# Eight modulation chunks on GpSimd, four kept as single rows, and a row gather that starts from the first picks

## The chip, the cores and the metric

One core of a Trainium2 chip runs the whole program in one launch. The metric is device time in microseconds of that core. The engines are named as in the profile: PE (TensorE), DVE (VectorE), ACT (ScalarE), POOL (GpSimd), SP (SyncE, which here only issues loads).

## What is computed

Two transformer layers with adaptive modulation over 256 tokens of width 1024 (then further feed-forward and attention layers, which the change does not touch). What matters here:

```python
mod = silu(c) @ ada_w[layer] + ada_b[layer]          # (1, 6*1024) per layer: shift, scale, gate, twice
kv_mod = silu(c) @ kv_ada_w + kv_ada_b               # (1, 2*1024)
# layer 0: mLSTM mixer; then peer_ffn; layer 1: shared k/v, stick-breaking attention; then peer_ffn
h = rmsnorm(x) * (1 + scale) + shift
# peer_ffn, per token and head: 16 best of 128 keys on two sides, 16 best of their 256 sums
expert = picked rows of peer_u / peer_v (16384 x 1024, float32)
act = gelu(einsum('thkd,td->thk', peer_u[expert], h))
x = x + gate * einsum('thk,thkd->td', softmax(best) * act, peer_v[expert])
```

The modulation vectors depend on `c` alone, so their 56 MiB of weights can be read and used at any time before the vector is needed.

## The kernel before

All work is float32, in two token tiles of 128. A list of stages is built in Python, and each engine's program walks through it; engines meet through semaphores. Between two stages that are not marked `soft` there is a barrier: every engine waits for `stage_done` of all four (`enter`, `leave`).

**Weights** come through a ring of six 512 KiB buffers `W`, filled by SP in a fixed order, each when the unit six places earlier has been used. A weight unit is split in two parts for PE: ACT copies the upper part (`upper_part`, line 659) and DVE, or for some units POOL, subtracts to get the lower part (`lower_part`, line 673). At a norm and at a turn, POOL has the first unit of the stage that follows (`split_before`); DVE does the other units only after that one.

**Modulation chunks.** The 28 vectors of 512 outputs (chunks 0 to 11 layer 0, 12 to 23 layer 1, 24 to 27 k/v) need 2 MiB of weights each, four ring units. PE forms the products (`products`, line 993), ACT moves the partial sums, PE adds them and the bias and spreads the result to all partitions (`whole`, line 1005), ACT stores it (`modulated`, line 1955). A stage's `ada` list says which chunks lie in it.

**The stages around the change**, in order: norm (four chunks), the first mixer product, `mixer_in` (four), `mlstm` with eight heads and eight chunks, one for each head, the head norm (two), turn, `ma_w_out`, norm (two), `queries` (eight), `weave`. `queries` computes query vectors and key scores, and DVE then picks experts for the first token tile in two halves (`PICK_FIRST`, lines 2669 to 2733). In `weave` POOL issues 1024 gathers (line 793) of 128 rows each, 512 KiB a gather, into a ring of 16 places, four of which lie in `KVMOD` and `MOD`; DVE forms dots with the u rows (line 2780), PE mixes the v rows (line 1364), and the second token tile's picks and the attention of layer 1 are woven in at fixed places. Windows 0 to 7 are u and v of tile 0, tile 1, then the same for layer 1. A gather may go when the row 16 places earlier has been used (`expert_free`, `mix_free`).

```python
def enter(eng, st):
    if st["n"] and not st.get("soft"):
        eng.wait_ge(stage_done, 4 * groups[st["n"]])
```

## Time and profile before

| | us |
|---|---|
| median of 3 runs | 2937.53 |
| lowest, highest | 2933.68, 2939.81 |
| span of the profiled execution | 2939.4 |
| its own device time | not listed apart from the span |
| PE busy | 2007.3 (68%) |
| DVE busy | 1805.0 (61%) |
| ACT busy | 885.9 (30%) |
| POOL busy | 1025.8 (35%) |
| chain of waits: PE, DMA, DVE, issue, POOL | 46%, 22%, 12%, 10%, 8% |

Busy shares are averages over stages that have different limits, so they tell little alone. The windows view gives the same numbers for a stretch, with the busy share of the 16 DMA engines and the GB/s that they moved. The timeline lists instructions with start and length; in brackets is the idle time before one, and what ended it. The chain of waits follows the last instruction back to what released it, and so on.

### The profile page before, as it was taken

To read this page: it belongs to the slowest core of one execution; us is meant where nothing else is said; L and a number is where in the kernel's file an instruction comes from. 1 tells how busy PE (TensorE), PEld (TensorE's weight loads), DVE (VectorE), ACT (ScalarE), POOL (GpSimd) and SP (SyncE) were. 2 spreads that over 40 slices of the span, in tenths; PEclk is the share of its full clock that TensorE was granted. 3 is DMA by queue.
4 is the path that set the end of the run, shared out by engine and by line. 5 is a ranking of instruction groups with operands and counts; after the bars stand their busy time and mean duration, and the time that the engine had idled before them with its cause. 6 is when DMAs were issued, how large, how long until landed. Compare 5 with 4: busy or idle time off the path is not lost.

```text
span 2939.4 us, 31241 instructions
## 1 busy us (share of the span) xinstructions
PE 2007.3 (68%) x10214; PEld 1326.0 (45%) x10214; DVE 1805.0 (61%) x3268; ACT 885.9 (30%) x1397; POOL 1025.8 (35%) x1078
## 2 busy tenths in 40 slices
PE   7988700455338645468500357998899999998998
PEld 5547300112122212223100014887788878887887
DVE  3555799805791555961689403666666666765765
ACT  4433200001121010311000002555555555564555
POOL 1003277776475574665777672001000000000000
PEclk9999855788758768678855688999899999998999
DMA  7776899999999999999999996665156556542664
GB/s 266 255 289 193 338 409 410 409 409 409 409 409 409 407 405 409 400 358 409 409 409 410 410 409 258 189 186 167 44 179 186 176 164 188 174 152 78 183 190 141
DMA packets 237517, 860.00 MB, mean 293 GB/s; under 512 B 27326, under 2 KB 27812, under 8 KB 237148
## 3 DMA queue, kind: packets, MB, share of 16 engines
q0 software_dynamic: 147456, 536.94, 46.0%
q1 hardware_dynamic: 87840, 318.81, 32.7%
q10 hardware_dynamic: 2108, 2.86, 0.3%
q8 instruction: 57, 0.93, 0.1%
q14 instruction: 56, 0.46, 0.0%
HBM read 857.43 MB, written 1.05 MB: 292 GB/s over the span
## 4 chain that ended last, share of the span: by engine, by line
PE 46%; DMA 22%; DVE 12%; issue 10%; POOL 8%; ACT 2%; DVEq 1%; ACTq 0%; SPq 0%; POOLq 0%
PE ps L1605 11%; PE ps L1618 7%; DMA sb_arena<-in_peer_v,sb_arena 7%; POOL sb_arena L793 6%; DVE sb_arena L2780 6%; PE ps L1607 6%; DMA sb_arena<-in_peer_u,sb_arena 6%; DMA sb_mod<-in_peer_v,sb_arena 5%; PE ps L901 5%; PE ps L1364 3%; PE ps L1134 2%; DMA sb_w<-in_ada_w 2%; PE ps L1310 2%; PE ps L993 1%; DMA sb_kvmod<-in_peer_u,sb_arena 1%
## 5 line engine op out<-in xcount | busy, mean ns | idle before, releaser
L673 DVE TENSOR_TENSOR sb_w_lo<-sb_w,sb_w_hi 128x1024 fp32r<-128x1024 f32 (+2 forms) x386 | 455.9, 1212 | 202.4 <-ACT sb_w_hi L659 202.2
L1605 PE MATMUL ps<-sb_xT,sb_w_hi 128*128 128x512 f32 x1408 | 501.8, 399 | 0.0
L2780 DVE CUSTOM_DVE_ANT_0 sb_arena<-sb_arena,ps 128x1024 f32<-128x1024 f32 x384 | 457.5, 1218 | 69.7 <-DMA sb_arena<-in_peer_u,sb_arena 46.5
L659 ACT ACTIVATE sb_w_hi<-sb_w 128x1024 fp32r<-128x1024 f32 (+2 forms) x397 | 398.9, 1040 | 180.6 <-DMA sb_w<-in_ffn 92.4
L793 POOL DMA_INDIRECT sb_arena<-in_peer_u,sb_arena x384 | 361.5, 941 | 216.7 <-DVE sb_arena L2780 87.5
L793 POOL DMA_INDIRECT sb_arena<-in_peer_v,sb_arena x384 | 369.1, 961 | 174.7 <-issue 101.5
L1607 PE MATMUL ps<-sb_xT,sb_w_lo 128*128 128x256 f32 x1408 | 395.6, 281 | 0.0
L1364 PE MATMUL ps<-sb_arena 128*32 128x512 f32 x1536 | 247.3, 775 | 179.3 <-DMA sb_arena<-in_peer_v,sb_arena 176.6
L1605 PEld LDWEIGHTS ps<-sb_xT,sb_w_hi 128*128 128x128 f32 x1408 | 265.2, 188 | 65.0 <-issue 0.5
L1607 PEld LDWEIGHTS ps<-sb_xT,sb_w_lo 128*128 128x128 f32 x1408 | 266.5, 189 | 3.1
L1354 PE MATMUL ps<-sb_ident,sb_arena 128*128 128x128 f32 x4 | 1.9, 474 | 328.0 <-DVE sb_arena L2790 328.0
L1364 PEld LDWEIGHTS ps<-sb_arena 128*32 128x32 f32 x1536 | 55.1, 129 | 366.0 <-issue 363.0
L804 POOL TENSOR_TENSOR sb_arena<-sb_arena,sb_rs 128x512 f32<-128x512 f32 (+1 forms) x4 | 6.9, 1740 | 553.6 <-DVEq L2948 553.6
L1397 PE MATMUL ps<-sb_w,sb_w_hi_whole 128*128 128x512 f32 x384 | 181.0, 616 | 23.4 <-DMA sb_w<-in_sb_w_q 8.8
L1618 PE MATMUL ps<-sb_w_hi,sb_arena_r 128*128 128x512 f32 x672 | 194.8, 391 | 0.0
L1364 PE MATMUL ps<-sb_kvmod,sb_arena 128*32 128x512 f32 x256 | 94.3, 875 | 87.9 <-DMA sb_mod<-in_peer_v,sb_arena 87.9
L1354 PEld LDWEIGHTS ps<-sb_ident,sb_arena 128*128 128x128 f32 x4 | 0.7, 181 | 328.9 <-DVE sb_arena L2790 328.9
L1397 PEld LDWEIGHTS ps<-sb_w,sb_w_hi_whole 128*128 128x128 f32 x384 | 70.9, 194 | 134.4 <-issue 94.2
L1618 PEld LDWEIGHTS ps<-sb_w_hi,sb_arena_r 128*128 128x128 f32 x672 | 120.1, 188 | 24.6
L901 PE MATMUL ps<-sb_w_hi,sb_xT 128*128 128x512 f32 (+1 forms) x384 | 121.9, 396 | 2.3 <-DVE sb_xT L2545 2.3
L673 POOL TENSOR_TENSOR sb_w_lo<-sb_w,sb_w_hi 128x1024 fp32r<-128x1024 f32 x11 | 26.7, 2445 | 254.5 <-ACT sb_w_hi L659 254.3
L993 PE MATMUL ps<-sb_w,sb_ccol 128*32 128x512 f32 x448 | 88.6, 668 | 28.3 <-DMA sb_w<-in_ada_w 17.8
(457 smaller groups left out, 3463.2 us busy)
## 6 DMA issues: line engine op xcount, KB each, us to landing
sb_w<-in_ffn SPq DMA_DIRECT2D x264, 512.0 KB, 3.5
sb_w<-in_ada_w SPq DMA_DIRECT2D x112, 512.0 KB, 6.1
sb_w<-in_peer_w_q SPq DMA_DIRECT2D x48, 512.0 KB, 8.2
sb_w<-in_kv_w SPq DMA_DIRECT2D x32, 512.0 KB, 9.1
sb_w<-in_fox_w_in SPq DMA_DIRECT2D x24, 512.0 KB, 3.2
sb_w<-in_ma_w_vo SPq DMA_DIRECT2D x16, 512.0 KB, 6.0
sb_w<-in_sb_w_q SPq DMA_DIRECT2D x16, 512.0 KB, 13.3
sb_w<-in_sb_w_out SPq DMA_DIRECT2D x16, 512.0 KB, 13.3
```

The costliest lines, as they stand in the source:

```text
L659: nc.scalar.activation(columns_of(st, q, WH[:, pos % RING, :]), columns_of(st, q, W[:, pos % RING, :]), ACT.Copy).then_inc(hi_ready, 1)
L673: e.tensor_tensor(lo, w, hi.bitcast(F32), ALU.subtract).then_inc(lo_ready, 1)
L793: pool.indirect_dma_start(row_at(r), None, d[("peer_v" if kind else "peer_u") + str(layer)], bass.IndirectOffsetOnAxis(ap=(LISTED if kind ...
L901: ins = mm(PS[:, st["pairs"][q % PAIRS][t], 0:width], lhs(a, 2 * u + k, t), w[b][:, k, :], start=u + k + n == 0, stop=u == per - 1 and k = ...
L993: ins = mm(PS[32 * g:32 * g + 32, bank, :], ccol[:, kk:kk + 1].to_broadcast([P, 32]), w[:, k, :], start=kk < 4, stop=kk >= 4)
L1134: ins = mm(PS[:, pair + t, :], XT[a][:, xt + 2 * u + k, t * P:(t + 1) * P], w[b][:, k, :], start=u + k + n == 0, stop=u == kc // 2 - 1 and ...
L1364: ins = mm(PS[32 * g:32 * g + 32, c, :], WIDE[:, k, g, :], row_at(w * PSLOTS + TICK * k + g)[:, c * TW:(c + 1) * TW], start=k == 0, stop=k ...
L1397: ins = mm(PS[:, 5 + cols % 3, :], x[:, 2 * u + k, :], W[:, units % RING, k * TW:(k + 1) * TW], start=u + k == 0, stop=u == 3 and k == 1)
L1605: mm(PS[:, bank, :].rearrange("p (x s) -> p x s", x=2), w[0][:, k, :], XTB[:, k, :, :], start=k == 0, stop=k == KD - 1, skip_group_check=True)
L1607: ins = mm(PS[:, bank, 0:S], w[1][:, k, :], XT[0][:, k, :], start=False, stop=k == KD - 1, skip_group_check=True)
L1618: ins = mm(PS[:, 4 + 2 * t + half, :], f_hidden[x][:, f % 2, t * P:(t + 1) * P], w[c][:, half * TW:(half + 1) * TW], start=False, stop=Fal ...
L2780: v.tensor_tensor_reduce(out=x, in0=x, in1=PS[:, 0:2, :].rearrange("p a b -> p (a b)"), scale=1.0, scalar=0.0, op0=ALU.mult, op1=ALU.add, ...
```

## The change

- Chunks 24 to 27 and 12 to 15 are computed on POOL (`background`), which loads their weights itself, in two buffers of its own (`BACK_SLOT`): six after the first norm, two after the turn. A unit is two multiplications by a column of `silu(c)` and one or two additions, 128x512 each; the sum over partitions is left to PE, which has matrix products with ones in `weave`.
- Chunks 18 to 21 move to `mlstm` and the head norm. Since `MOD` is still in use there, each is kept as one row (`KEPT_ROWS`, in the tile `warm`) and spread later, in `weave`. `mlstm` has six chunks in place of eight, `queries` two in place of eight.
- `weave` is soft: there is no barrier ahead of it. The first gather waits for the first half's picks, the 65th for the second half's. DVE's first dots wait for nothing but their rows; ACT puts the first tile in PSUM within `queries`, and issues the small gain loads there.
- POOL takes no part in barriers any more.
- DVE's first picks wait for all eight background chunks (`back_ready`), whose buffers lie where the picks' results go.

```diff
+        BACKGROUND = (24, 25, 26, 27, 12, 13, 14, 15)
+        EARLY_CHUNKS = 6
+        KEPT = (18, 19, 20, 21)
+        BACK_SLOT = [part(16384 + 1024 * n, 2, TW) for n in range(2)]
+        BACK_TMP = own_column[:, :, :].rearrange("p a b -> p (a b)")
...
-        stage("mlstm", ada=(8, 9, 10, 11, 12, 13, 14, 15))
-        headnorm(MH, MV, (m_h, "ma_hnorm_g", 1.0), times=m_o, ada=(26, 27))
+        stage("mlstm", ada=(8, 9, 10, 11, 18, 19))
+        headnorm(MH, MV, (m_h, "ma_hnorm_g", 1.0), times=m_o, ada=(20, 21))
...
-        stage("queries", weights="peer_w_q0", ada=(18, 19, 20, 21, 24, 25, 22, 23), soft=True)
+        stage("queries", weights="peer_w_q0", ada=(22, 23), soft=True)
...
-        stage("weave", loads=loads * NT, gain=len(gains))
+        stage("weave", loads=loads * NT, gain=len(gains), soft=True)
...
-                eng.wait_ge(stage_done, 4 * groups[st["n"]])
+                eng.wait_ge(stage_done, 3 * groups[st["n"]])
...
+            def background(first, end):
+
+                def load(n):
+
+                    c, u = BACKGROUND[n // 4], n % 4
+                    pool.dma_start(BACK_SLOT[n % 2], d["ada_w1"][4 * (c - 12) + u].rearrange("p (k n) -> p k n", n=TW)
+                                   ).then_inc(back_loaded[n % 2], 16)
+
+                for n in range(4 * first, 4 * first + 2):
+                    load(n)
+                for n in range(4 * first, 4 * end):
+                    total = modulation(BACKGROUND[n // 4])[0]
+                    pool.wait_ge(back_loaded[n % 2], 16 * (n // 2 + 1))
+                    for k in range(2):
+                        kk = n % 4 * 2 + k
+                        pool.tensor_scalar(BACK_TMP[:, k * TW:(k + 1) * TW] if kk else total, BACK_SLOT[n % 2][:, k, :],
+                                           ccol[:, kk:kk + 1], None, ALU.mult)
+                    pool.drain()
+                    if n + 2 < 4 * end:
+                        load(n + 2)
+                    for k in range(2):
+                        if n % 4 + k:
+                            pool.tensor_tensor(total, total, BACK_TMP[:, k * TW:(k + 1) * TW], ALU.add)
+                            pool.drain()
+                    if n % 4 == 3:
+                        pool.sem_inc(SEM["back_ready"], 1)
...
-                    if kind == 0 and w and n in ((0,) if w == 2 else (0, PSLOTS // 2)):
+                    if kind == 0 and n in ((0,) if w == 2 else (0, PSLOTS // 2)):
 
-                        claim("picked", at(st, "picked", {2: 1, 4: 2, 6: 4}[w] + (n > 0)))
+                        claim("picked", at(st, "picked", {0: -1, 2: 1, 4: 2, 6: 4}[w] + (n > 0)))
...
             for st in STAGES:
-                enter(pool, st)
...
-                leave(pool, st)
+                if st["n"] == 0:
+                    pool.wait_ge(SEM["h_ready"], at(st, "h_ready", NT))
+                    pool.wait_ge(SEM["cond_ready"], 1)
+                    background(0, EARLY_CHUNKS)
+                elif st["kind"] == "turn":
+                    background(EARLY_CHUNKS, len(BACKGROUND))
...
+                tile_in_psum(0)
                 f(GATE0, mod(5), ACT.Copy)
                 act.drain()
-                modulations(st, 0, 6)
+                gains_in()
+                modulations(st)
                 top_exp(1)
-                modulations(st, 6)
...
                 dve.wait_ge(SEM["score_out0"], at(st, "score_out0", 1))
+                dve.wait_ge(SEM["back_ready"], len(BACKGROUND))
                 dve.drain()
```

POOL's order of instructions, from the first norm to the norm ahead of `queries`, before (each row is one instruction, with what it waits for; line 673 is the split of a weight unit):

```order
L673 TENSOR_TENSOR sb_w_lo<-sb_w,sb_w_hi 128x1024 [waits hi_ready]
L673 TENSOR_TENSOR sb_w_lo<-sb_w,sb_w_hi 128x1024 [waits stage_done,hi_ready]
L673 TENSOR_TENSOR sb_w_lo<-sb_w,sb_w_hi 128x1024 [waits hi_ready,stage_done]
L673 TENSOR_TENSOR sb_w_lo<-sb_w,sb_w_hi 128x1024 [waits hi_ready,lo_ready]
L673 TENSOR_TENSOR sb_w_lo<-sb_w,sb_w_hi 128x1024 [waits hi_ready] x5
```

and in the changed kernel, from the first of these (the split is now line 683, line 799 multiplies, line 806 adds):

```order
L683 TENSOR_TENSOR sb_w_lo<-sb_w,sb_w_hi 128x1024 [waits hi_ready]
L789 DMA sb_arena<-in_ada_w 128x1024 [waits cond_ready,h_ready]
L789 DMA sb_arena<-in_ada_w 128x1024
L799 TENSOR_SCALAR sb_kvmod<-sb_arena,sb_ccol 128x512 [waits back_loaded0]
L799 TENSOR_SCALAR sb_own_column<-sb_arena,sb_ccol 128x512
L789 DMA sb_arena<-in_ada_w 128x1024
L806 TENSOR_TENSOR sb_kvmod<-sb_kvmod,sb_own_column 128x512
L799 TENSOR_SCALAR sb_own_column<-sb_arena,sb_ccol 128x512 [waits back_loaded1]
L799 TENSOR_SCALAR sb_own_column<-sb_arena,sb_ccol 128x512
L789 DMA sb_arena<-in_ada_w 128x1024
L806 TENSOR_TENSOR sb_kvmod<-sb_kvmod,sb_own_column 128x512 x2
```

Twenty-four such units stand between the first split and the second one, and eight more between the second and the third, which is the first unit of `queries`.

POOL at the start of the gather, before:

```order
L823 TENSOR_TENSOR sb_arena_r<-sb_arena,sb_arena_r 128x256 [waits turned_taken0] x4
L793 DMA sb_arena<-in_peer_u,sb_arena 128x1024 [waits stage_done]
L793 DMA sb_arena<-in_peer_u,sb_arena 128x1024 x11
L793 DMA sb_kvmod<-in_peer_u,sb_arena 128x1024 [waits gains_turned]
L793 DMA sb_kvmod<-in_peer_u,sb_arena 128x1024
```

and changed:

```order
L871 TENSOR_TENSOR sb_arena_r<-sb_arena,sb_arena_r 128x256 [waits turned_taken0] x4
L778 MEMSET sb_own_column 128x1024
L780 AFFINE_SELECT sb_own_column<-sb_own_column 128x1024
L841 DMA sb_arena<-in_peer_u,sb_arena 128x1024 [waits late_scored,picked]
L841 DMA sb_arena<-in_peer_u,sb_arena 128x1024 x11
L841 DMA sb_kvmod<-in_peer_u,sb_arena 128x1024 [waits gains_turned]
```

The first gather hangs on the picks and on the late scores instead of on the barrier, and the two instructions that make `own_column` have come here from the start of the program.

## Rows read from the trace of the kernel before

**Rows 1.** Windows: us in stretch, each engine's busy us (instructions), PE clock, DMA share, GB/s

```profile
38.00:63.00 25.00, 23.49 (x196) 23.49 (x196) 13.37 (x16) 10.79 (x14) 0.42 (x1) 1.00 0.50 147
63.00:131.00 68.00, 62.97 (x313) 43.52 (x312) 38.27 (x69) 34.13 (x49) 0.00 (x0) 1.00 0.78 263
131.00:185.00 54.00, 50.50 (x243) 21.34 (x242) 24.48 (x88) 14.21 (x27) 0.00 (x0) 0.94 0.85 308
202.00:246.00 44.00, 34.42 (x155) 23.25 (x153) 23.69 (x29) 16.57 (x27) 4.09 (x2) 0.92 0.61 206
312.00:342.00 30.00, 27.31 (x109) 4.80 (x100) 28.04 (x115) 7.20 (x13) 0.00 (x0) 1.00 0.99 388
355.00:490.00 135.00, 4.15 (x35) 3.83 (x35) 128.51 (x212) 4.38 (x23) 101.59 (x109) 0.50 1.03 409
...
1200.00:1300.00 100.00, 50.41 (x209) 28.28 (x210) 88.14 (x140) 30.98 (x33) 63.40 (x69) 0.66 0.95 367
1600.00:1800.00 200.00, 82.85 (x485) 18.30 (x489) 47.81 (x74) 4.63 (x6) 138.59 (x148) 0.74 1.03 409
```

**Rows 2.** Timeline of DVE, from the end of the first half's picks to the first dots

```profile
311.61 0.23 DVE L2733 TENSOR_TENSOR sb_arena<-sb_arena 128x64 f32<-128x64 f32 x1
322.31 1.22 DVE L2695 TENSOR_TENSOR sb_arena<-sb_arena 128x1024 f32<-128x1024 f32 x1
...
341.92 0.23 DVE L2733 TENSOR_TENSOR sb_arena<-sb_arena 128x64 f32<-128x64 f32 x1
355.21 1.22 DVE L2780 CUSTOM_DVE_ANT_0 sb_arena<-sb_arena,ps 128x1024 f32<-128x1024 f32 x1 [13.07 <-ACT ps L2015]
356.36 1.21 DVE L2780 CUSTOM_DVE_ANT_0 sb_arena<-sb_arena,ps 128x1024 f32<-128x1024 f32 x1
```

**Rows 3.** Timeline of POOL: three splits and the first gather (start us, us, what)

```profile
35.55 2.87 POOL L673 TENSOR_TENSOR sb_w_lo<-sb_w,sb_w_hi 128x1024 fp32r<-128x1024 f32 x1 [26.96 <-ACT sb_w_hi L659]
202.07 2.37 POOL L673 TENSOR_TENSOR sb_w_lo<-sb_w,sb_w_hi 128x1024 fp32r<-128x1024 f32 x1 [163.65 <-ACT sb_w_hi L659]
244.28 2.36 POOL L673 TENSOR_TENSOR sb_w_lo<-sb_w,sb_w_hi 128x1024 fp32r<-128x1024 f32 x1 [39.84 <-ACT sb_w_hi L659]
...
347.50 1.12 POOL L793 DMA_INDIRECT sb_arena<-in_peer_u,sb_arena  x1 [48.43 <-ACTq L485]
```

**Rows 4.** Chain of waits in order of time, 340 to 400 us (start us, us, what)

```profile
364.14 6.15 DMA sb_kvmod<-in_peer_u,sb_arena
```

**Rows 5.** Timeline of the SyncE queue: issues of modulation units

```profile
119.84 68.72 SPq L694 DMA_DIRECT2D sb_w<-in_ada_w  x40
...
283.22 54.09 SPq L694 DMA_DIRECT2D sb_w<-in_ada_w  x32
```

**Rows 6.** Timeline of DVE and PE, end of the head norm and its turn

```profile
196.17 2.36 DVE L2614 TENSOR_TENSOR sb_arena<-sb_arena 128x1024 f32<-128x1024 f32 x2
...
200.77 1.97 PE L1118 MATMUL ps<-sb_ident,sb_arena 128*128 128x128 f32 x16 [0.72 <-ACTq L485]
```

**Rows 7.** Chain of waits, whole span: first products of the queries stage

```profile
247.19 27.55 PE ps L1310 x216
```

**Rows 8.** Groups of POOL by form: count, busy us, mean ns

```profile
L793 POOL DMA_INDIRECT sb_arena<-in_peer_u,sb_arena x384 | 361.5, 941 | 216.7 <-DVE sb_arena L2780 87.5 <-issue 79.6 <-ACTq L485 48.4
...
L767 POOL TENSOR_SCALAR_AFFINE_SELECT sb_own_column<-sb_own_column 128x1024 f32<-128x1024 f32 x1 | 1.3, 1265 | 0.2 <-issue 0.2
L738 POOL MEMSET sb_zrow<- 128x512 f32 x1 | 0.5, 518 | 0.0
```

**Rows 9.** One line of POOL, L804: ns min/median/max

```profile
L804 POOL TENSOR_TENSOR sb_arena<-sb_arena,sb_rs x4: 1128/1905/2024, 2044.2 to 2605.6; 128x512 f32<-128x512 f32 x2, 128x1024 f32<-128x1024 f32 x2
```

**Rows 10.** Groups of DVE by form, 38 to 185 us

```profile
L673 DVE TENSOR_TENSOR sb_w_lo<-sb_w,sb_w_hi 128x1024 fp32r<-128x1024 f32 x25 | 30.2, 1222 | 28.0 <-ACT sb_w_hi L659 27.9
```

**Rows 11.** Timeline of POOL and of DVE, both at work on SBUF

```profile
287.79 4.77 POOL L673 TENSOR_TENSOR sb_w_lo<-sb_w,sb_w_hi 128x1024 fp32r<-128x1024 f32 x2
...
290.20 3.44 DVE L2695 TENSOR_TENSOR sb_arena<-sb_arena 128x1024 f32<-128x1024 f32 x1
```

More of the change, by code:

```diff
@@ L792, in weave @@
                         claim("gains_turned", 1)
+                    if r == 2 * PSLOTS:
+                        claim("row_spread", len(KEPT))
+                        pool.memset(warm[:, :].bitcast(F32), 1.0)
+                        pool.drain().then_inc(consts_ready, 1)
                     pool.indirect_dma_start(
@@ L925, in prep @@
                 if st["woven"]:
+                    pe.wait_ge(consts_ready, 3)
                     keep_warm(8)
@@ L1277, in mlstm @@
                        ).then_inc(SEM["pv_ready"], 1)
-                whole(st, MH - 1)
             def queries(st):
@@ L1325, in queries @@
                 key_products(1, 0, 4)
-                key_products(1, 8, 6)
-                for n in range(1, 8):
+                key_products(1, 8, 6).then_inc(SEM["late_scored"], 1)
+                for n in range(1, len(st["ada"])):
                     products(st, n)
                     whole(st, n - 1)
-                whole(st, 7)
+                whole(st, len(st["ada"]) - 1)
             def weave(st):
@@ L1882, in mlstm, with tile_in_psum, gains_in @@
                     f(m_w[:, h % 2, :], m_w[:, h % 2, :], ACT.Exp).then_inc(SEM["exp_ready"], 1)
-                    part_of(st, h)
-                    if 0 < h:
+                    if h < len(st["ada"]):
+                        part_of(st, h)
+                    if 0 < h <= len(st["ada"]):
                         modulated(st, h - 1)
-                modulated(st, MH - 1)
+            def tile_in_psum(t):
+                for c in range(2):
+                    ins = f(PS[:, c, :], H[:, t, c * TW:(c + 1) * TW], ACT.Copy)
+                ins.then_inc(SEM["h_in_psum"], 1)
+            def gains_in():
+                row = 0
+                for name, n in column_gains:
+                    act.dma_start(w_gains[row:row + n, :], d[name].rearrange("(k p) -> k p", p=P)
+                                  ).then_inc(gains_loaded, 16)
+                    row += n
+                for name in ("k_norm_g", "sb_q_norm_g"):
+                    for c in range(2):
+                        act.dma_start(w_gains[row:row + 1, c * SD:(c + 1) * SD], d[name].unsqueeze(0)
+                                      ).then_inc(gains_loaded, 16)
+                    row += 1
+                for name, n in WOVEN_GAINS:
+                    act.dma_start(w_gains[row:row + n, :], d[name].rearrange("(k p) -> k p", p=P)
+                                  ).then_inc(gains_loaded, 16)
+                    row += n
+                row_of_bias = row
+                for row, name in enumerate(("fox_g_qn", "fox_g_kn", "mla_g_qn", "mla_g_kn")):
+                    act.dma_start(w_head_gains[row:row + 1, :], d[name][0:64].unsqueeze(0)).then_inc(gains_loaded, 16)
+                for name, first in (("ada_b1", D), ("kv_ada_b", D), ("ada_b1", 0), ("kv_ada_b", 0)):
+                    act.dma_start(w_gains[row_of_bias:row_of_bias + KD, :],
+                                  d[name][first:first + D].rearrange("(k p) -> k p", p=P)).then_inc(gains_loaded, 16)
+                    row_of_bias += KD
             def queries(st):
@@ L1952, in modulated @@
                 pairs = spare_banks(st)
-                dst, is_scale = modulation(st["ada"][n])
+                c = st["ada"][n]
+                dst, is_scale = modulation(c)
+                rows = slice(0, P)
+                if c in KEPT:
+                    rows = slice(32 * KEPT.index(c), 32 * KEPT.index(c) + 1)
+                    dst = KEPT_ROWS[rows, :]
                 act.wait_ge(SEM["whole_ready"], at(st, "whole_ready", n + 1))
-                f(dst, PS[:, pairs[n % len(pairs)][1], :], ACT.Copy, bias=1.0 if is_scale else 0.0
+                f(dst, PS[rows, pairs[n % len(pairs)][1], :], ACT.Copy, bias=1.0 if is_scale else 0.0
                   ).then_inc(SEM["whole_taken"], 1)
@@ L2011, in gather @@
                             act.wait_ge(SEM["normed"], 4)
-                        if w:
-                            act.wait_ge(SEM["mix_taken"], w // 2)
-                        for c in range(2):
-                            ins = f(PS[:, c, :], H[:, t, c * TW:(c + 1) * TW], ACT.Copy)
-                        ins.then_inc(SEM["h_in_psum"], 1)
+                        act.wait_ge(SEM["mix_taken"], w // 2)
+                        tile_in_psum(t)
                     if kind and k == 0:
```

87 lines of the change are left out of this document (49 added, 38 removed).

## The prediction

> **What bounds the kernel now.** I read the windows first. From 355 us on, the DMA engines are booked to 1.03 and move 409 GB/s, and so they do at 1800 us; only 1200 to 1300 us falls to 367 GB/s, where DVE is busy 88 of 100 us [rows 1]. A gather is 524288 bytes, so at 409 GB/s one row costs 1.28 us. DVE's dots follow each other at 1.15 us [rows 2]: faster than the rows come, so DVE waits for them. The 1024 gathers are one long transfer-bound stretch, and what moves its start moves the end of the program by as much; behind it the stages are as before. The question is when the transfers start, and what state the 16-place ring is in when DVE begins.
>
> Then the timeline of DVE. The first half's picks end at 311.8 us, the second half's at 342.15; the first dot starts only at 355.2, after 13.07 us idle [rows 2]. POOL issues the first gather at 347.5 [rows 3]. Between 312 and 342 the DMA engines are at 0.99 [rows 1], but with modulation weights: SP issues 32 such units, the last of them at about 337 us [rows 5]. Ahead of that DMA has room: 0.50, 0.78, 0.85 and 0.61 in the four stretches from 38 to 246 us [rows 1], and POOL is almost idle there. That is the room which the change uses.
>
> **The gain at the start of the gather.** Before, row 13 of window 0 lands at 364.14 + 6.15 = 370.3 us [rows 4]; at 1.28 a row, row 16 lands at 374.1. After, let d be the shift of the queries stage. The first gather is issued at 311.8 + d, one follows each 1.24 us (the mean of 0.94 [rows 8] and a gap of 0.30), and after 20 us the ring is full, 10 us before the second half's picks end at 342.15 + d. DVE then starts at once, its rows and the tile in PSUM being there; row 16 is issued behind the first dot at about 343.6 + d. It lands some 5 us later (6.15 with a queue ahead of it, less here), at 348.6 + d. Against 374.1 that is 25.5 us - d. DVE has to keep up: its dot 127 would be done at 342.2 + 128 x 1.15 = 489.4, and row 127 lands at 348.6 + 111 x 1.28 = 490.7, so it just does. The two chunks left in queries, the small gain loads on ACT, the 32 products with ones on PE and the making of own_column (1.3 us and a memset [rows 8]) lie under the 30 us of the second half's picks: nothing, and a few us if they did not, since rows 12 to 15 wait for them and DVE reaches these only some 14 us into the dots. Without barriers for POOL nothing else is freed. The kept rows are spread in window 0, where PE is busy 4 of 135 us [rows 1]: nothing.
>
> **What POOL's work costs: d.** PE starts the queries products at 247.19 [rows 7], 0.55 us after POOL's split of 244.28 + 2.36 [rows 3]. That split now stands behind 32 background units, and DVE's splits and PE stand behind it. So d is POOL's lateness there.
>
> One chunk is 8 multiplications, 7 additions, 4 issues and 11 drains. An addition is 1.13 us (the shortest 128x512 with two inputs [rows 9]). A multiplication has no row: below is a memset of this size, 0.52, above the addition, 1.13; I take 0.63, half of the 128x1024 select, the nearest with one input [rows 8]. An issue is 1.24 as for a gather, a drain 0.2 (the gap before the select). Sum: 5.0 + 7.9 + 5.0 + 2.2 = 20.1 us, 5.0 a unit.
>
> To this comes the port. A DVE subtraction of 1.22 us took 3.44 when started at 290.2, beside two POOL subtractions from 287.79 to 292.56: it was done about 1.1 us after these; and POOL's split at 35.55 took 2.87 where its others take 2.37 [rows 2, 3, 11]. So each waits out the other's instruction. DVE is busy 76 us between 38 and 185 us [rows 1], of which 30.2 are the splits [rows 10]; with the convolution and the masks I put what collides at a third of the time. A unit has 3.75 POOL instructions on SBUF; each meets a DVE instruction with a chance of a third and waits half to all of 1.2 us: 0.8 to 1.5 us a unit. I take 0.9, near the lower end, since DVE works in bursts with gaps. **T = 5.9 us a unit**, with bounds 4.8 (memset price, no waits) and 7.5.
>
> The Trainium skill, SBUF — State Buffer, "SBUF: two separate sides", states this as an exclusive lock held for the full instruction, the loser fully blocked. If all 76 us of DVE work were to block POOL, the 24 early units would take 120 + 76 us, T = 8.2, and by the formula below the kernel would be slower; rows give this no more than its chance among the rivals, because most DVE instructions there read PSUM or are short.
>
> The first split ends at 38.4; two issues and a landing put the first multiplication at 44, and 24 units end at 44 + 141.6 = 186 us. The split at the turn is needed at 202. So the early batch is covered by the mixer stages, up to T = 6.5.
>
> The turn itself: mlstm has 8 units fewer. SP issued 40 units in 68.7 us, 1.72 us each [rows 5]: at most 13.8 us saved, at least nothing, or some us lost, because POOL now takes 0.5 MB each 5.9 us, 89 GB/s, from engines at 0.85. The heads' own work and the head norm on DVE until 198.5, then PE at 200.8 [rows 6], hold most of it. I take 2 us saved.
>
> The split at the turn then ends at 202.4, the first late multiplication is at 208, 8 units less the two issues that fall away take 47.2 - 2.5 = 44.7, to 252.8; the split 2.4, PE 0.55 later: 255.7. **d = 8.5 us.** The wait of DVE's picks for all chunks (278 us before) ends 25 us ahead of them: nothing.
>
> **Sum.** -25.5 + 8.5 = -17 us. The span of 2939.4 would be 2922; it stands 1.9 us over the median of 2937.5, inside the runs' spread, so for the median I give **2920.5**. By the bounds: T = 4.8 gives d = 0 and with the whole saving at the mixer d = -6: 2906 to 2912. Above T = 6.5 both batches count, PE starts at 52.6 + 32 T, and d = 32 T - 194.6: at 7.5 it is 45, 20 us slower.
>
> **Rivals.**
> 1. *POOL has time for all of it* (d from -6 to +2): 2906 to 2914. For it, SP's saved units; against it, eight units must fit between 208 and 242. 0.15.
> 2. *POOL is the new bound, and the kernel slower.* The place is the split at the turn, then the one of queries; the price 32 us for each us of T; it decides from T = 6.9 (d = 25.5). This needs the multiplication as dear as an addition (+1.0) and the waits for the port at their upper end, or about that. A typical case, T = 7.3, gives d = 39 and 2951. 0.14, and another 0.04 for the edge about zero.
> 3. *The main stream is stretched*: POOL's loads and port waits slow mixer_in and mlstm, where DMA was at 0.78 and PE waits for splits, by 8 to 15 us, and the turn comes late although POOL is early. Gain 2 to 9: 2929 to 2936. 0.12.
> 4. *The early gather gains nothing beyond the barrier*: the ring does not fill, because a wait for gains or late scores holds it or the kv loads come between; then only the 13 us of idle time on DVE go, less d: 2933. 0.05.
>
> The Trainium skill, GPSIMD Engine Reference, "Elementwise — side-by-side cycle accounting", puts a tight loop at 1.8 cycles an element, 769 ns for 512. With it the estimate for T would be 6.2 and d 11, some 2923; no run here shows it yet.
>
> **How the numbers follow.** The forecast has 0.50, with T from 5.0 to 6.6, that is 2911 to 2928. A change under 0.2%, 6 us, can't be told from none in this kernel. Faster: the forecast, rival 1, and half of 3 and 4: 0.73. Same: the rest of 3 and 4 and the edge of 2: 0.13. Slower: 0.14. The range holds the forecast, all of 1 but its best case, 3, 4 and the edge of 2: 2908 to 2943, about 0.85; its own range is the 2911 to 2928 above.
>
> **What would show it.** In the profile after: POOL's multiplications at 0.63 and additions at 1.13 to 1.3; the early batch done near 186 us, ahead of the turn; the split for queries at about 253, and PE's queries products from 256; DVE's first dot directly behind the picks, at about 351, with no idle time; 16 gathers out before that, then a gap, then 409 GB/s. I am wrong if the early batch ends after the turn's transposes, if the queries products start at 247 or earlier, if the first dot waits for a row, or if the stretch of 409 GB/s has holes that it had not before, apart from 1200 to 1300 us.

## The result, and the profile after the change

The changed kernel took 3044.49 us (median of 4 runs, 3037.34 to 3048.97) against 2938.67 for the kernel before beside it, a ratio of 1.0363 (95% interval 1.0349 to 1.0376). The forecast was 2920.5, the range ended at 2943, and slower had 0.14. In the runs below, one execution of no_drains_wide (3054.32 us) was in a slower state of the chip and is left out of its row. The span of the profiled execution is 3041.8, against 2939.4: 102.4 us more.

The page shows where to look. First GpSimd's busy time, then TensorE's line of the output projection, which now waits for a split of GpSimd, and the multiplication of the background work:

```profile
PE 1988.6 (65%) x10110; PEld 1329.1 (44%) x10110; DVE 1820.1 (60%) x3268; ACT 886.4 (29%) x1418; POOL 1230.3 (40%) x1231
...
L954 PE MATMUL ps<-sb_w_hi,sb_xT 128*128 128x512 f32 (+1 forms) x384 | 122.7, 398 | 81.5 <-POOL sb_w_lo L683 81.5
...
L799 POOL TENSOR_SCALAR sb_own_column<-sb_arena,sb_ccol 128x512 f32<-128x512 f32 x56 | 96.8, 1737 | 27.3 <-issue 27.3
```

The groups of POOL by form have the additions, with more of the same idle time:

```profile
L806 POOL TENSOR_TENSOR sb_kvmod<-sb_kvmod,sb_own_column 128x512 f32<-128x512 f32 x28 | 37.6, 1343 | 42.5 <-issue 42.1
L806 POOL TENSOR_TENSOR sb_mod<-sb_mod,sb_own_column 128x512 f32<-128x512 f32 x28 | 36.1, 1291 | 23.5 <-issue 22.1
```

The "issue" entries ahead of these instructions, 27.3 + 42.1 + 22.1 = 91.5 us, are idle time with no releaser that the profile can name. The timeline of POOL in the changed kernel shows what it is like (start us, us, what; in brackets the idle time ahead of it). An issue of the early batch and the two additions behind it; one whole unit with a load; the last unit of that batch, in which no load is issued any more, with the split behind it; and the split behind the late batch:

```profile
68.46 0.59 POOL L789 DMA_DIRECT2D sb_arena<-in_ada_w  x1 [0.56 <-issue]
69.07 1.39 POOL L806 TENSOR_TENSOR sb_kvmod<-sb_kvmod,sb_own_column 128x512 f32<-128x512 f32 x1
75.69 1.26 POOL L806 TENSOR_TENSOR sb_kvmod<-sb_kvmod,sb_own_column 128x512 f32<-128x512 f32 x1 [5.23 <-issue]
...
209.29 1.27 POOL L806 TENSOR_TENSOR sb_kvmod<-sb_kvmod,sb_own_column 128x512 f32<-128x512 f32 x1 [2.21 <-issue]
210.73 3.10 POOL L799 TENSOR_SCALAR sb_own_column<-sb_arena,sb_ccol 128x512 f32<-128x512 f32 x2 [0.17 <-issue]
214.38 0.58 POOL L789 DMA_DIRECT2D sb_arena<-in_ada_w  x1 [0.55 <-issue]
214.99 1.27 POOL L806 TENSOR_TENSOR sb_kvmod<-sb_kvmod,sb_own_column 128x512 f32<-128x512 f32 x1
218.45 1.26 POOL L806 TENSOR_TENSOR sb_kvmod<-sb_kvmod,sb_own_column 128x512 f32<-128x512 f32 x1 [2.19 <-issue]
...
278.31 3.10 POOL L799 TENSOR_SCALAR sb_own_column<-sb_arena,sb_ccol 128x512 f32<-128x512 f32 x2 [0.17 <-issue]
281.56 2.66 POOL L806 TENSOR_TENSOR sb_mod<-sb_mod,sb_own_column 128x512 f32<-128x512 f32 x2
284.40 2.34 POOL L683 TENSOR_TENSOR sb_w_lo<-sb_w,sb_w_hi 128x1024 fp32r<-128x1024 f32 x1 [0.18 <-issue]
...
363.74 2.34 POOL L683 TENSOR_TENSOR sb_w_lo<-sb_w,sb_w_hi 128x1024 fp32r<-128x1024 f32 x1 [0.18 <-issue]
```

A unit with no load takes 6.1 us (278.31 to 284.40), one with a load 9.2 here (209.29 to 218.45) and up to 13.2 earlier (between the issues at 124.92 and 138.16). The difference is almost all one idle stretch, always at the first drain behind the load (`pool.drain()`, which is there to hold the next instruction until the ones before it are done). Of the 14 loads issued from 48.7 to 190.4 us, the instruction behind that drain starts 4.1 to 8.0 us after the issue (48.71 to 53.34 the first, 167.57 to 175.60 the longest). The same line's transfers (one line of POOL, L789, 43 to 200 us: their duration, and the time to landing):

```profile
L789 POOL DMA_DIRECT2D sb_arena<-in_ada_w x14: 580/585/592, 48.7 to 190.4; - x14
...
DMA to landing us min/median/max: 4.0/5.2/7.9
```

The two ranges are the same, and so are the single loads: in each of the 14, the instruction starts 0.1 to 0.5 us after that load's own landing (issued at 68.46, landed after 6.7 us, next addition at 75.69). The drain seems to wait until the load has landed. The split of [rows 3] at 202.07 thus comes at 284.40 and that of 244.28 at 363.74; the queries products of [rows 7] start at 366.22 instead of 247.19, **119 us late**.

The gather begins as foreseen: twelve rows from 431.96 on (the end of the first half's picks, 311.8 before, plus 120), four more from 453.24 on, when the gains are done, and DVE's first dot of [rows 2] at 461.17, without the 13.07 us of idle time. But there is a second stop, which was in no step of the prediction. Timeline of POOL at row 128 of the gather in the changed kernel, then windows there (as in rows 1):

```profile
766.60 0.93 POOL L841 DMA_INDIRECT sb_mod<-in_peer_v,sb_arena  x1 [0.30 <-issue]
767.53 0.54 POOL L839 MEMSET sb_warm<- 128x512 f32 x1
782.16 0.94 POOL L841 DMA_INDIRECT sb_arena<-in_peer_u,sb_arena  x1 [14.09 <-issue]
```

```profile
768.00:772.00 4.00, 3.08 (x16) 0.73 (x16) 0.00 (x0) 0.00 (x0) 0.07 (x1) 0.64 1.03 410
772.00:776.00 4.00, 2.32 (x20) 0.50 (x16) 0.00 (x0) 0.00 (x0) 0.00 (x0) 0.93 0.74 294
776.00:780.00 4.00, 0.97 (x8) 0.46 (x12) 0.00 (x0) 0.00 (x0) 0.00 (x0) 0.92 0.05 20
780.00:784.00 4.00, 2.38 (x12) 0.27 (x4) 1.43 (x2) 0.26 (x1) 1.53 (x2) 0.65 0.06 11
```

The refill of the warm tile is followed by a drain; GpSimd issues nothing for 14 us, the DMA engines run empty (share 0.05), and the stretch 700 to 900 us moves 387 GB/s where it moved 409 before.

### The profile page after: what moved, and what is told of

The parts are those of the page before. It is cut to its first block, busy times and chain, and to the rows that moved or that the text cites. A ratio compares the mean times of both kernels' runs of the same rounds, so it can differ in the third digit from the quotient of the medians.

```text
span 3041.8 us, 31232 instructions
## 1 busy us (share of the span) xinstructions
PE 1988.6 (65%) x10110; PEld 1329.1 (44%) x10110; DVE 1820.1 (60%) x3268; ACT 886.4 (29%) x1418; POOL 1230.3 (40%) x1231
## 4 chain that ended last, share of the span: by engine, by line
PE 37%; DVE 15%; DMA 15%; issue 15%; POOL 10%; POOLq 5%; ACT 1%; DVEq 1%; ACTq 0%
PE ps L1669 11%; DVE sb_arena L2870 7%; PE ps L1682 7%; DMA sb_arena<-in_peer_u,sb_arena 6%; PE ps L1671 5%; POOL sb_arena L841 5%; DMA sb_arena<-in_peer_v,sb_arena 4%; DMA sb_mod<-in_peer_v,sb_arena 4%; PE ps L954 4%; POOLq L807 2%; PE ps L1428 2%; POOLq L801 2%; PE ps L1188 2%; POOL sb_own_column L799 2%; PE ps L1461 1%
## 5 line engine op out<-in xcount | busy, mean ns | idle before, releaser
L1428 PE MATMUL ps<-sb_arena 128*32 128x512 f32 x1536 | 257.1, 801 | 197.6 <-DMA sb_arena<-in_peer_v,sb_arena 194.8
L1671 PEld LDWEIGHTS ps<-sb_xT,sb_w_lo 128*128 128x128 f32 x1408 | 266.4, 189 | 3.1
L1428 PE MATMUL ps<-sb_kvmod,sb_arena 128*32 128x512 f32 x256 | 81.9, 770 | 72.7 <-DMA sb_mod<-in_peer_v,sb_arena 72.7
L954 PEld LDWEIGHTS ps<-sb_w_hi,sb_xT 128*128 128x128 f32 x384 | 75.5, 197 | 95.3 <-issue 81.8
L799 POOL TENSOR_SCALAR sb_own_column<-sb_arena,sb_ccol 128x512 f32<-128x512 f32 x56 | 96.8, 1737 | 27.3 <-issue 27.3
```

The costliest lines, as they stand in the source:

```text
L799: pool.tensor_scalar(BACK_TMP[:, k * TW:(k + 1) * TW] if kk else total, BACK_SLOT[n % 2][:, k, :], ccol[:, kk:kk + 1], None, ALU.mult)
L954: ins = mm(PS[:, st["pairs"][q % PAIRS][t], 0:width], lhs(a, 2 * u + k, t), w[b][:, k, :], start=u + k + n == 0, stop=u == per - 1 and k = ...
L1428: ins = mm(PS[32 * g:32 * g + 32, c, :], WIDE[:, k, g, :], row_at(w * PSLOTS + TICK * k + g)[:, c * TW:(c + 1) * TW], start=k == 0, stop=k ...
L1671: ins = mm(PS[:, bank, 0:S], w[1][:, k, :], XT[0][:, k, :], start=False, stop=k == KD - 1, skip_group_check=True)
```

## The experiments

Spans and medians are in us; ratios are to the kernel before, run beside each. No_loads, the three without background work, loads_only, mults_only and adds_only leave work out and serve as probes only. "Products" is the start of the queries products, 247.19 before.

| kernel | split at the turn | products | span | median | ratio to before (95%) |
|---|---|---|---|---|---|
| changed | 284.4 | 366.2 | 3041.8 | 3044.5 | 1.0363 (1.0349 to 1.0376) |
| own_sem | 217.5 | 281.2 | 2956.4 | 2958.3 | 1.0068 (1.0051 to 1.0085) |
| no_loads | 210.9 | 268.0 | 2944.8 | 2944.0 | 1.0021 (1.0011 to 1.0030) |
| no_background | 191.0 | 237.6 | 2914.3 | 2915.3 | 0.9924 (0.9907 to 0.9940) |
| no_bg_both | 192.8 | 239.4 | 2933.3 | 2934.8 | 0.9984 (0.9975 to 0.9994) |
| no_bg_no_drain | 194.6 | 240.9 | 2908.0 | 2904.4 | 0.9887 (0.9870 to 0.9903) |
| no_drains | 215.7 | 279.6 | 2949.4 | 2952.4 | 1.0055 (1.0038 to 1.0072) |
| no_drains_wide | 251.2 | 305.0 | 2973.6 | 2975.2 | 1.0129 (1.0108 to 1.0150) |
| seven | 250.4 | 297.0 | 2963.3 | 2968.6 | 1.0109 (1.0092 to 1.0126) |
| loads_only | 198.4 | 245.0 | 2911.2 | 2910.9 | 0.9908 (0.9887 to 0.9930) |
| mults_only | 202.9 | 254.2 | 2922.5 | 2923.7 | 0.9948 (0.9933 to 0.9964) |
| adds_only | 207.9 | 254.4 | 2922.8 | 2925.6 | 0.9961 (0.9945 to 0.9976) |
| four | 210.3 | 255.7 | 2954.9 | 2957.1 | 1.0064 (1.0044 to 1.0084) |
| before_drain | 200.2 | 246.6 | 2943.5 | 2946.0 | 1.0037 (1.0025 to 1.0050) |
| six_one | 219.7 | 266.4 | 2935.9 | 2933.0 | 0.9985 (0.9975 to 0.9994) |
| five_one | 214.7 | 264.3 | 2931.8 | 2932.1 | 0.9984 (0.9974 to 0.9993) |

### Is it the drain? own_sem, no_loads

```diff
-                    pool.drain()
+                    pool.wait_ge(back_step, back_steps[0])
```

(each multiplication and addition counts up `back_step`.)

> In GpSimd's background work each drain is replaced: every multiplication and addition counts up a semaphore of its own, and GpSimd waits for that count before the next dependent instruction. Data, order, loads and instructions are otherwise those of the changed kernel. Theory A (a drain behind a load that GpSimd itself has issued waits until that load has landed, so loads and computing take turns): the idle time of 2.0 to 6.1 us behind the first addition goes, a unit takes 6.2 to 6.8 us instead of 10, the early batch is done near 200 us instead of 284, the queries products start at 256 to 275 instead of 366, and the time is 2925 to 2945 instead of 3044. Rival B (the DMA issue itself, or a lock of the port beside DVE, holds GpSimd for that time, whatever it waits with): a unit stays near 10 us, and the time within 10 us of 3044.

The time is 2958.3 and the products start at 281.2: B is refuted, and A held in direction, though its figures were too low (13 us in time, 6 in the products, and a unit at 7.1 instead of 6.2 to 6.8). POOL's timeline in own_sem, early in the mixer:

```profile
58.86 3.11 POOL L810 TENSOR_SCALAR sb_own_column<-sb_arena,sb_ccol 128x512 f32<-128x512 f32 x2
62.26 0.59 POOL L791 DMA_DIRECT2D sb_arena<-in_ada_w  x1 [0.30 <-POOL sb_own_column L810]
62.88 2.68 POOL L817 TENSOR_TENSOR sb_kvmod<-sb_kvmod,sb_own_column 128x512 f32<-128x512 f32 x2
65.65 3.96 POOL L810 TENSOR_SCALAR sb_own_column<-sb_arena,sb_ccol 128x512 f32<-128x512 f32 x2
69.91 0.58 POOL L791 DMA_DIRECT2D sb_arena<-in_ada_w  x1 [0.30 <-POOL sb_own_column L810]
```

The additions follow the issue at once; this unit is 6.8 us (58.86 to 65.65), and the early batch, from 43.02 to 214.1 (the split at the turn starts at 217.50 after 3.42 idle), has 7.1 a unit instead of 10.0. The same order, data, loads and arithmetic, with another way to wait, gives back 86 us.

> Leaves out 30 of the 32 loads of the background work, 15 MiB of modulation weights (the first two units' weights are used for all); the drains, the 64 multiplications and the 56 additions stay. Theory A (the drain waits for the own load): without loads no gap is left, a unit takes 6.2 to 6.8 us, the early batch is done at 195 to 205 us, and since SP's transfers have the DMA engines to themselves, the time is 2915 to 2935. Rival B (the arithmetic with port waits is what takes 10 us): the early batch still ends after 260 us and the time is over 3010. Rival C (half and half): between.

No gap is left here either, with the drains in place: it takes a load and a drain together. But the time is 9 us over A's range. The early batch ends at 198.2, within A's figures, yet the turn itself comes only at 210.9 (the split waits 12.68 us for ACT): the main stream is late by itself, which the runs on DVE below take up.

### What does the early gather give? no_background, no_bg_both, no_bg_no_drain

```diff
-                for n in range(4 * first, 4 * first + 2):
+                for c in BACKGROUND[first:end]:
+                    pool.memset(modulation(c)[0], 0.0)
```

> Leaves out all of the background work, loads and arithmetic of 8 of the 28 modulation chunks (they are set to zero). The lateness d of the queries stage is then nothing or below, and what is left is the gain of the early gather alone. By the prediction this is 25.5 us, and up to 6 more from the shorter mixer: 2907 to 2914. From where the changed kernel's weave ended (span +102 at a lateness of 119), 16.6 us: 2918 to 2924. If the early gather gains nothing but the idle 13 us of DVE: 2925 to 2928. A time over 2933 would say that something else than GpSimd's lateness costs.

> As no_background (8 of 28 modulation chunks left out and set to zero), and GpSimd's first gather waits for both halves' picks instead of the first half's. Against no_background this takes away the head start of the ring, and leaves the removed barrier and the shorter stages. If the head start is what gains, this is 10 to 15 us slower than no_background, and its first dot waits for a row as before the change. If the bound is elsewhere in the weave (DVE's dots at its start), the two are within 4 us.

> As no_background (8 of 28 modulation chunks left out and set to zero), and at row 128 of the gather, where GpSimd refills the warm tile, the drain goes: the memset itself counts up the semaphore. Theory A (a drain waits for all gathers that GpSimd has issued: 13.6 us without an issue there, and the DMA engines at 0.05 to 0.2): the hole goes, the stretch 500 to 700 us is at 409 GB/s instead of 388, and the time is 9 to 13 us below the 2915.3 of no_background: 2902 to 2906. Rival (the hole is only moved, or caught up in the stage after): within 3 us of 2915.

No_background took 23 us less than before, its products being 9.6 us early; no_bg_both, without the head start of the ring, is 19.5 us slower, more than expected. Its first dot waits for a row, the other's doesn't. DVE's first dot in no_bg_both, then in no_background:

```profile
339.62 1.22 DVE L2857 CUSTOM_DVE_ANT_0 sb_arena<-sb_arena,ps 128x1024 f32<-128x1024 f32 x1 [5.55 <-DMA sb_arena<-in_peer_u,sb_arena]
```

```profile
332.54 1.22 DVE L2857 CUSTOM_DVE_ANT_0 sb_arena<-sb_arena,ps 128x1024 f32<-128x1024 f32 x1 [0.23 <-issue]
```

No_bg_no_drain changes one line of no_background:

```diff
-                        pool.memset(warm[:, :].bitcast(F32), 1.0)
-                        pool.drain().then_inc(consts_ready, 1)
+                        pool.memset(warm[:, :].bitcast(F32), 1.0).then_inc(consts_ready, 1)
```

That is 11 us less again (2904.4), the stretch 500 to 700 us is back at 409 GB/s from 388, and the next row is issued 0.16 us behind the memset.

### The same drain in the kernel before: before_drain

```diff
+                    if r == 2 * PSLOTS:
+                        pool.drain()
```

> The kernel before, with a single drain on GpSimd ahead of row 128 of the gather and nothing else. Theory A (the drain waits for all of GpSimd's gathers that are on their way, and no new one is issued meanwhile): a hole of 12 to 15 us in the issues and a loss of 9 to 12 us: 2947 to 2951. Rival (a drain costs the 0.2 us seen between GpSimd's own arithmetic, and the hole in the changed kernel came from the wait for the kept rows): within 2 us of before.

Measured: +8.7 us on the medians, ratio 1.0037 (1.0025 to 1.0050), just under A's range (9 to 12) and outside the rival (within 2). POOL's timeline and windows of before_drain:

```profile
669.06 0.93 POOL L795 DMA_INDIRECT sb_mod<-in_peer_v,sb_arena  x1 [0.30 <-issue]
684.63 0.94 POOL L795 DMA_INDIRECT sb_arena<-in_peer_u,sb_arena  x1 [14.64 <-issue]
```

```profile
672.00:676.00 4.00, 2.78 (x16) 0.45 (x8) 0.00 (x0) 0.00 (x0) 0.00 (x0) 0.71 1.03 410
676.00:680.00 4.00, 1.92 (x16) 0.50 (x16) 0.00 (x0) 0.00 (x0) 0.00 (x0) 1.00 0.43 173
680.00:684.00 4.00, 2.47 (x12) 0.68 (x16) 0.00 (x0) 0.00 (x0) 0.00 (x0) 0.65 0.02 6
```

One instruction, in a kernel that is otherwise untouched, empties the DMA engines. So the mechanism does not need anything of the change. Here the stop outlasts the transfers: the last row ahead of the drain lands 12.3 us after its issue, at 681.4, and the next is issued 3.3 us later. In no_background and own_sem it is 3.3 us as well. No run shows what these 3.3 us are.

### What is left without drains: no_drains, no_drains_wide, seven

> The changed kernel, complete, with own_sem's waits in the background work and without the drain at row 128. From own_sem's 2958.3 less the hole of 9 to 13 us: 2945 to 2949. Sum of parts: queries products 34 us late, gain at the gather 24, no hole: +10 on 2938, 2948.

Measured 2952.4, 3 us above the range; still 15 us slower than before. Against own_sem the missing drain at row 128 gives 5.9 us here, not 9 to 13, with the products 1.7 us earlier. Two attempts to shorten GpSimd's work followed.

```diff
-                    for k in range(2):
-                        step(pool.tensor_scalar(...))
+                    step(pool.tensor_tensor(tmp, BACK_SLOT[n % 2][:, :, :],
+                                            ccol[:, kk:kk + 2].unsqueeze(2).to_broadcast([P, 2, TW]), ALU.mult))
```

> As no_drains, and the two 128x512 multiplications of a unit (1.56 us each at best) become one 128x1024 tensor_tensor with the condition's two columns broadcast (2.4 us by the splits of this shape). If GpSimd's own time decides (theory A): a unit falls by 0.8 to 1.5 us, and the queries products start 15 to 25 us sooner than in own_sem (281): 256 to 266; time 2925 to 2935. If the stretch of the main stream by GpSimd's work beside DVE decides (theory C, seen in no_loads, where the early batch was done at 198 and the split at the turn still waited for ACT until 210.9, against 191.0 in no_background): at most 8 us sooner, 2940 to 2946.

> As no_drains_wide, with 7 chunks on GpSimd instead of 8: chunk 15 goes back to the mLSTM stage, and GpSimd's late batch halves to 4 units. If the late batch is what makes queries late, its end comes about 22 us sooner, and the time falls by 10 to 20 us against no_drains_wide, less up to 7 us for four more units through mLSTM. If the early part decides, the two are within 4 us or this one is slower.

Both theories for no_drains_wide missed, in sign too: it is 23 us slower than no_drains. GpSimd did less (121.4 us busy from 43 to 195 us, against 141.2), and waited 75.6 us for the turn, which came at 251.2. It is the main stream that went slow. (In seven, chunk 15 is summed on TensorE into all 128 partitions and with its bias, so its gain is counted over and its values are wrong; the amount of work is not changed by it. It is 7 us faster than no_drains_wide, its products 8 us earlier and its turn no earlier, so here both the late batch and the early part count.) Groups of DVE by form, 40 to 195 us, for no_background, no_drains and no_drains_wide:

```profile
L683 DVE TENSOR_TENSOR sb_w_lo<-sb_w,sb_w_hi 128x1024 fp32r<-128x1024 f32 x26 | 31.5, 1223 | 27.6 <-ACT sb_w_hi L669 27.5
...
L2736 DVE SCALAR_TENSOR_TENSOR sb_arena<-ps,sb_arena 128x384 f32<-128x384 f32 x8 | 4.5, 558 | 1.0
L2579 DVE SCALAR_TENSOR_TENSOR sb_arena<-sb_arena 128x255 f32<-128x255 f32 x8 | 3.9, 484 | 0.6
```

```profile
L685 DVE TENSOR_TENSOR sb_w_lo<-sb_w,sb_w_hi 128x1024 fp32r<-128x1024 f32 x25 | 37.2, 1504 | 21.7 <-ACT sb_w_hi L671 21.6
...
L2602 DVE SCALAR_TENSOR_TENSOR sb_arena<-sb_arena 128x255 f32<-128x255 f32 x8 | 7.0, 881 | 0.6
...
L2759 DVE SCALAR_TENSOR_TENSOR sb_arena<-ps,sb_arena 128x384 f32<-128x384 f32 x8 | 4.5, 558 | 1.0
```

```profile
L685 DVE TENSOR_TENSOR sb_w_lo<-sb_w,sb_w_hi 128x1024 fp32r<-128x1024 f32 x25 | 46.1, 1857 | 19.2 <-ACT sb_w_hi L671 19.1
...
L2602 DVE SCALAR_TENSOR_TENSOR sb_arena<-sb_arena 128x255 f32<-128x255 f32 x8 | 11.0, 1369 | 0.6
```

A split of DVE goes from 1223 to 1504 and 1857 ns, a convolution step from 484 to 881 and 1369; an instruction that reads PSUM stays at 558 (no_background and no_drains; of no_drains_wide this window has none). TensorE waits for the splits: its wait on L1160 for DVE is 15.5 us in no_drains and 45.8 in no_drains_wide.

### Which instruction holds DVE off: loads_only, mults_only, adds_only

Each is no_drains with the arithmetic, the additions or the multiplications left out.

> As no_drains, with all 32 loads of the background work and none of its arithmetic (the 8 chunks' multiplications and additions are left out; only a memset a chunk). The question is what stretches the main stream, whose weights at the turn are ready for GpSimd's split at 191.0 us in no_background and at 215.7 in no_drains. Theory C (GpSimd's arithmetic holds DVE off its instructions: the DVE splits' mean there is 1504 ns against 1223): the turn's split at 191 to 196, time 2904 to 2912. Rival D (the 16 MiB of loads take the DMA engines from SP's weights): at 205 to 215, time 2918 to 2935.

> As no_drains, without the 56 additions of the background work (each multiplication overwrites the last product). 64 tensor_scalar instructions of 128x512 remain. If one-input instructions of GpSimd hold DVE off as two-input ones do (theory C1: it goes by busy time): GpSimd is busy 100 us instead of 176, and the turn's split stands at 203 to 207. If they don't (theory C2: it is the two-input form that holds DVE off; no_drains_wide, with that form for the multiplication too, had DVE's splits at 1857 ns and the turn at 251): 191 to 198, DVE's splits at 1220 to 1280 ns.

> As no_drains, without the 64 multiplications (the loaded weights are added as they are, without the condition's factor). 56 tensor_tensor instructions of 128x512 remain, and the next load is issued behind them. C1 (busy time): GpSimd is busy 76 us, the turn's split at 200 to 204. C2 (the two-input form): 208 to 216, DVE's splits at 1450 to 1550 ns, as in no_drains.

The turn comes at 198.4, 202.9 and 207.9, against 215.7 with both. The loads cost 4 to 7 us (three kernels without them have the turn at 191.0, 192.8 and 194.6, so part of it is scatter), and rival D is refuted. With the multiplications GpSimd is busy for 97 of the 152 us from 43 to 195 and the turn is 4.5 us later than with the loads alone; with the additions it is 76 and 9.5. Per us of GpSimd's time that would be 0.05 for the one-input form and 0.13 for the two-input form. It rests on one profile of each, with some 4 us of scatter in the turn. DVE's splits, 1223, 1260 and 1336 ns, and its convolution steps, 484, 617 and 1089, point the same way. Neither C1 nor C2 had the sizes; the order of the two forms is C2's. With both together it is 17.3 us, 3 more than the sum. That GpSimd's arithmetic makes the turn late is shown; that the number of inputs is the reason is likely and no more.

### Can a split of the chunks pay? four, six_one, five_one

```diff
-        BACKGROUND = (24, 25, 26, 27, 12, 13, 14, 15)
+        BACKGROUND = (24, 25, 26, 27, 12, 13)
-        EARLY_CHUNKS = 6
+        EARLY_CHUNKS = 5
-        stage("mlstm", ada=(8, 9, 10, 11, 18, 19))
+        stage("mlstm", ada=(8, 9, 10, 11, 15, 18, 19))
-        model_norm("norm_ffn_g0", mod(3), mod(4), ada=(16, 17))
+        model_norm("norm_ffn_g0", mod(3), mod(4), ada=(16, 17, 14))
-                f(dst, PS[rows, pairs[n % len(pairs)][1], :], ACT.Copy, bias=1.0 if is_scale else 0.0
+                f(dst, PS[rows, pairs[n % len(pairs)][1], :], ACT.Copy, scale=1.0 / P if c in ON_PE else 1.0,
+                  bias=1.0 if is_scale and c not in ON_PE else 0.0
```

(five_one, over no_drains, with ON_PE = (14, 15).)

> A version of the whole kernel: as no_drains, with 4 chunks (24 to 27) on GpSimd, all before the turn, and chunks 12 to 15 back on TensorE (12 in the mLSTM stage, 13 to 15 in queries; each scaled by 1/128 and without its bias when it is taken from PSUM, since the gains are summed over partitions). If each early chunk costs the main stream 4 us and each late one 9 (no_drains, turn 215.7 and queries products 279.6, against 191 and 237.6), the turn's split stands at 210 to 215, the queries products at 256 to 262, and with up to 15 us for the three chunks in queries the time is 2924 to 2941: from faster than the kernel before to level with it. If GpSimd's early chunks cost in the order of 10 us each: over 2945.

> The whole kernel, as no_drains, with chunks 24 to 27, 12 and 13 early and only 14 late on GpSimd; chunk 15 goes to the mLSTM stage on TensorE. If the late batch decides (no_drains: it ended at 276.9, where without it the queries products would have started at 215.7 + 46.6 = 262.3 instead of 279.6): turn up to 5.5 us later, at 218 to 221, queries products at 265 to 268, time 2938 to 2942. If the early part decides and the late batch is hidden anyway: 2952 to 2957.

> The whole kernel, as six_one, with five chunks early (24 to 27, 12), 13 late, and chunk 14 on TensorE between the output projection and queries (with 16 and 17, where the DMA engines are busy 0.42 to 0.52). Against six_one one early chunk of GpSimd goes: 3 to 4 us off the mixer if its price is a sixth of the 25 us of stretch and loads, and one chunk more on SP's queue behind the turn: 0 to 5 us on. Time 2933 to 2943; a gain on the kernel before would be at most 5 us.

Four had its turn at 210.3 and its products at 255.7, as expected, yet took 2957.1, outside 2924 to 2941, and is slow for another reason. POOL's timeline in four:

```profile
336.39 0.94 POOL L852 DMA_INDIRECT sb_arena<-in_peer_u,sb_arena  x1 [0.30 <-issue]
378.08 0.93 POOL L852 DMA_INDIRECT sb_kvmod<-in_peer_u,sb_arena  x1 [40.75 <-PE ps L1414]
```

Row 12 waits 40.75 us for the gains, which wait for all of the queries stage's chunks, and the DMA engines are at 0.17 from 360 to 370 us and 0.06 from 370 to 380. DVE's picks of the second half wait too, 12.73 us for ACT. With two chunks in queries the gains cost 5 to 9 us and the first dot waits for nothing. This is read from the trace; no run tests it alone. Six_one came in 5 us under its range, five_one just below its own. Taking one of the two late chunks off GpSimd brought the products from 279.6 to 266.4, though the turn came 4 us later: in five_one the late batch is done at 250.2, and the split waits for ACT:

```profile
246.50 3.73 POOL L818 TENSOR_TENSOR sb_mod<-sb_mod,sb_own_column 128x512 f32<-128x512 f32 x2
261.35 2.36 POOL L686 TENSOR_TENSOR sb_w_lo<-sb_w,sb_w_hi 128x1024 fp32r<-128x1024 f32 x1 [11.11 <-ACT sb_w_hi L672]
```

Both are 4 to 5 us faster than the kernel before, with intervals that leave 1 out, though by less than 0.2%, and 112 us faster than the changed kernel.

## Why the prediction was wrong, step by step

**The gain of the early gather, 25.5 us: right.** In no_bg_no_drain the products are 6.3 us early and the span is 31.4 shorter, so the gather gives 25.1. In no_background the span is 25.1 shorter; of this 9.6 are the earlier products, and the hole at row 128 has taken 10, so the gather gives 25.1 - 9.6 + 10 = 25.5. Rival 4 is refuted; of its 13 us barrier, no_bg_both shows 7.5 on DVE (idle 5.55 instead of 13.07). The head start of the ring is the larger part: no_bg_both, which lacks it, keeps 6.1 - 7.8 + 10 = 8.3 us of the 25.

**d = 32 T - 194.6: right, T wrong.** This is the step that failed: the price of a unit, 5.9 us with the drain at 0.2, where the runs show 9.8. Put in the measured T: 241 us for 24 early units and 73 for 8 late ones, 9.8 on the mean, gives d = 119; measured 119.0. In own_sem, T = 7.1 gives 33; measured 34.0. T had been built as follows:

| term | predicted | measured |
|---|---|---|
| multiplication 128x512 | 0.63 | 1.56 |
| addition 128x512 | 1.13 | 1.27 to 1.30 |
| issue of a load | 1.24 | 0.59, and 0.30 ahead of it |
| drain | 0.2 | 0.17 with no load ahead; to the landing, 4.1 to 8.0 from the issue, with one |
| unit without port waits or waits for a load | 5.0 | about 6.4 (own_sem: 6.75 with two additions, 260.11 to 266.86; 5.40 with one, 73.40 to 78.80) |
| port waits a unit | 0.9 | about 0.7 (7.1 in own_sem less 6.4) |
| whole unit | 5.9 | 9.8 |

Two errors have different weights. The multiplication was bounded by 0.52 and 1.13 and lay outside: 1.9 us a unit, 1.4 net, since the issue is cheaper. Own_sem has this error and not the wait at the drains: T 7.1, d 34 and 17 us more span with the hole at row 128. That is rival 2, at about the price it was given, and by itself it already puts the time (2958.3) outside the range. The drain added 2.7 us a unit (9.8 less 7.1), 86 us over 32 units, and was in no bound. Its price had been read from a place where GpSimd had no transfer on its way, and used where it always had one. The Trainium skill, GPSIMD Engine Reference, "Elementwise — side-by-side cycle accounting", has 769 ns for 512 elements in a tight loop and a dearer two-input form; here the one-input multiplication with a per-partition factor is the dearer, 1.56 against 1.27, so the estimate of 6.2 that rested on it fell too.

**Nothing for row 128: wrong by 6 to 11 us.** The memset and the drain stood in the changed kernel's gather and were not priced. Measured 11.0 (no_bg_no_drain), 8.7 (before_drain) and 5.9 (no_drains against own_sem); 10 is used below.

**The turn, 2 us saved: too little, covered here.** Without background work the turn comes at 191.0, 11 us ahead of 202.07; with the loads alone at 198.4. In the changed kernel GpSimd's early batch ends at 284.4, long after, so this had no effect.

**The sum with these.** Span less 2939.4 = lateness of the products - 25 + 10 where the drain at row 128 is in: for the changed kernel 104 (measured 102.4), own_sem 19 (17.0), no_drains 7 (10.0), no_drains_wide 33 (34.2), seven 25 (23.9), mults_only -18 (-16.9), six_one -6 (-3.5), five_one -8 (-7.6). The 25 comes from no_bg_no_drain, the 10 from it and before_drain; the kernels of this list test them. So nothing of the size of the miss is left unexplained in the change. Four does not fit (-17 by this rule, 15.5 measured), because of its wait at row 12. Before_drain, whose products are level, has 4.1 by the one span and 8.7 by the medians where the rule says 9, and this scatter of some 5 us between executions bounds what the rule can tell.

**Port waits.** Their size on GpSimd was about right. That they work both ways, and that DVE's side of it stands on the path, was rival 3, priced at 8 to 15 us: without drains it is 17 us for the arithmetic and 4 to 7 for the loads (turn at 215.7 against 191.0 to 194.6). In the changed kernel itself it is covered, GpSimd being later still. The Trainium skill, SBUF — State Buffer, "SBUF: two separate sides", gives the lock to instructions of DVE with two SBUF inputs or in a fast mode, and leaves the others alone; the rows agree, 558 ns unchanged with a PSUM input, 484 to 881 without.

**Rival 2** is what happened, by a cause that it did not name: the split at the turn, then that of queries, with d far beyond its point of decision, 25.5. The range failed because T's bounds, 4.8 to 7.5, held only arithmetic and port, and no case in which the two halves of the pipeline, load and compute, exclude each other.

## What to carry to other kernels

Don't put a drain behind a DMA issue on GpSimd's queue if the loads are meant to run beside its work: here it turned a double buffer into a single one, and in the gather it emptied the ring. Let the instruction that must be finished count up a semaphore, and wait for that. Price an instruction that the trace doesn't show from the context in which it will stand (what is in flight on its queue), and give every added line of a change a price, a memset with a drain too. And "free" time on GpSimd is shared with DVE: part of what GpSimd's arithmetic takes is paid by DVE's SBUF instructions, and in the one case tried, fewer and larger instructions cost more than small ones.
